# The inverse roots of the norms of x and the latents as a power of -1/2 on GpSimd

## What was changed

The sum of squares becomes a mean of squares through the scale of the squaring activation, which ScalarE does as before. The addition of epsilon and the inverse root are two small instructions on GpSimd, an addition and a power, where VectorE added and multiplied, ScalarE took the root and VectorE the reciprocal. GpSimd's program per block is then: x's root of block n+3, the low part of h of block n+2, the latents' root of block n; and behind every second block the weights as before. In the first stage the two roots stand ahead of GpSimd's subtraction for the weights. The norm of the sample tokens stays as it was.

```diff
     def square_x(act, n, b):
...
-        act.activation(x_junk[:], xt[:, b, :], ACT.Square, accum_out=x_stat[:, b:b + 1]).then_inc(x_squared, 1)
-
-    def x_variance(dve, n, b):
-        dve.wait_ge(x_squared, n + 1)
-        dve.tensor_scalar(x_stat[:, b:b + 1], x_stat[:, b:b + 1], 1.0 / D, EPS, ALU.mult, ALU.add).then_inc(x_var_ready, 1)
-
-    def x_rms(act, n, b):
-        act.wait_ge(x_var_ready, n + 1)
-        act.activation(x_stat[:, b:b + 1], x_stat[:, b:b + 1], ACT.Sqrt).then_inc(x_sd_ready, 1)
-
-    def x_rstd(dve, n, b):
-        dve.wait_ge(x_sd_ready, n + 1)
-        dve.reciprocal(rstd[:, bass.ds(n, 1)], x_stat[:, b:b + 1]).then_inc(rstd_ready, 1)
+        act.activation(x_junk[:], xt[:, b, :], ACT.Square, scale=D ** -0.5,
+                       accum_out=x_stat[:, b:b + 1]).then_inc(x_squared, 1)
+
+    def x_rstd(pool, n, b):
+        pool.wait_ge(x_squared, n + 1)
+        pool.tensor_tensor(x_stat[:, b:b + 1], x_stat[:, b:b + 1], epsilon[:, 0:1], ALU.add).then_inc(x_eps_added, 1)
+        pool.wait_ge(x_eps_added, n + 1)
+        pool.tensor_tensor(rstd[:, bass.ds(n, 1)], x_stat[:, b:b + 1], half[:, 0:1], ALU.pow).then_inc(rstd_ready, 1)
...
         def _(pool):
...
             pool.tensor_copy(mask_q[:], masks[:, 0, :])
             pool.tensor_copy(mask_k[:], masks[:, 1, :])
+            pool.wait_ge(half_set, 1)
+            for n in range(2):
+                x_rstd(pool, n, n)
             pool.wait_ge(wa_hi_ready, 1)
             pool.tensor_tensor(wa[1][:], wa_raw[:], wa[0][:].bitcast(F32), ALU.subtract).then_inc(wa_lo_ready, 1)
...
             def body(i):
                 for b in range(2):
                     n = 2 * i + b
-                    if exists(n + 3, NB):
-                        x_rms(act, n + 3, 1 - b)
                     act.wait_ge(z_done, n + 1)
...
                     if exists(n + 2, NB):
                         h_high(n + 2, b)
-                    act.wait_ge(var_ready, n + 1)
-                    act.activation(stat[:, b, :], stat[:, b, :], ACT.Sqrt).then_inc(sd_ready, 1)
...
+            def lat_root(n, b):
+                pool.wait_ge(ss_ready, n + 1)
+                pool.tensor_tensor(stat[:, b, :], stat[:, b, :], epsilon[:], ALU.add).then_inc(eps_added, 1)
+                pool.wait_ge(eps_added, n + 1)
+                pool.tensor_tensor(stat[:, b, :], stat[:, b, :], half[:], ALU.pow).then_inc(root_ready, 1)
+
             def body(i):
                 for b in range(2):
+                    if exists(2 * i + b + 3, NB):
+                        x_rstd(pool, 2 * i + b + 3, 1 - b)
                     if exists(2 * i + b + 2, NB):
                         h_low(2 * i + b + 2, b)
+                    lat_root(2 * i + b, b)
                 pool.wait_ge(wb_hi, i + 1)
                 pool.tensor_tensor(wb[1][:, ds(i, 1), :], wraw[:].unsqueeze(1), wb[0][:, ds(i, 1), :].bitcast(F32),
                                    ALU.subtract).then_inc(wb_lo, 1)
...
                     if exists(n + 3, NB):
-                        x_variance(dve, n + 3, 1 - b)
-                        x_rstd(dve, n + 3, 1 - b)
                         scale_x(dve, n + 3, 1 - b)
                     dve.wait_ge(ss_ready, n + 1)
-                    dve.tensor_scalar(stat[:, b, 0:1], stat[:, b, 0:1], 1.0 / QL, EPS, ALU.mult, ALU.add)
-                    dve.tensor_scalar(stat[:, b, 1:2], stat[:, b, 1:2], 1.0 / KVL, EPS, ALU.mult, ALU.add).then_inc(var_ready, 1)
-
...
-                    dve.wait_ge(sd_ready, n + 1)
-                    dve.reciprocal(stat[:, b, :], stat[:, b, :]).then_inc(step_done, 1)
-                    dve.wait_ge(step_done, 2 * n + 2)
+                    dve.wait_ge(root_ready, n + 1)
                     dve.scalar_tensor_tensor(out=lat[:, b, 0:QL], in0=z[:, 0:QL], scalar=stat[:, b, 0:1], in1=qn_w[:],
                                              op0=ALU.mult, op1=ALU.mult)
```

More of the change, by code:

```diff
@@ L133, in build @@
     rstd = keep("rstd", [P, NB], F32)
+    half = keep("minus_half", [P, 2], F32)
+    epsilon = keep("epsilon", [P, 2], F32)
     coef_a = keep("coef_a", [P, KC, NC], F32)
@@ L153, in build @@
     x_in = [stage_semaphore(nc, both_sems, "x_in0"), stage_semaphore(nc, both_sems, "x_in1")]
-    x_squared, x_var_ready, x_sd_ready, rstd_ready, x_scaled, mod_out = (
-        stage_semaphore(nc, both_sems, name)
-        for name in ("x_squared", "x_var_ready", "x_sd_ready", "rstd_ready", "x_scaled", "mod_out"))
+    x_squared, x_eps_added, rstd_ready, x_scaled, mod_out = (
+        stage_semaphore(nc, both_sems, name) for name in ("x_squared", "x_eps_added", "rstd_ready", "x_scaled", "mod_out"))
     def square_x(act, n, b):
@@ L215, in build @@
         ada_in = [sem(f"ada_in{k}") for k in range(NA)]
-        wa_in = sem("wa_in")
+        wa_in, half_set = sem("wa_in"), sem("half_set")
         c_turned, c_ready, vec_turned, vec_ready = sem("c_turned"), sem("c_ready"), sem("vec_turned"), sem("vec_ready")
@@ L262, in _ @@
                 square_x(act, n, n)
-            for n in range(2):
-                x_rms(act, n, n)
         @block.gpsimd
@@ L268, in _ @@
             pool.memset(ones[:], 1.0)
+            pool.memset(epsilon[:], EPS)
+            pool.memset(half[:], -0.5).then_inc(half_set, 1)
             for part in hs:
@@ L289, in _ @@
             dve.tensor_scalar(xs[:], xs[:], rstd_s[:], None, ALU.mult).then_inc(xs_scaled, 1)
[L290 to L293, removed]
             for n in range(2):
@@ L385, in build @@
             sem("x_turned"), sem("h_ready"), sem("h_hi"), sem("h_lo"))
-        z_done, ss_ready, var_ready, sd_ready, step_done = (
-            sem("z_done"), sem("ss_ready"), sem("var_ready"), sem("sd_ready"), sem("step_done"))
+        z_done, ss_ready, eps_added, root_ready, step_done = (
+            sem("z_done"), sem("ss_ready"), sem("eps_added"), sem("root_ready"), sem("step_done"))
         lat_ready, lat_turned, lat_kept = sem("lat_ready"), sem("lat_turned"), sem("lat_kept")
@@ L438, in body @@
                     if exists(n - 2, NB):
-                        act.wait_ge(var_ready, n - 1)
-                    act.activation(junk[:, b, 0:QL], ps_z[:, b, 0:QL], ACT.Square, accum_out=stat[:, b, 0:1])
-                    act.activation(junk[:, b, OFF_KV:OFF_KR], ps_z[:, b, OFF_KV:OFF_KR], ACT.Square,
+                        act.wait_ge(lat_ready, n - 1)
+                    act.activation(junk[:, b, 0:QL], ps_z[:, b, 0:QL], ACT.Square, scale=QL ** -0.5,
+                                   accum_out=stat[:, b, 0:1])
+                    act.activation(junk[:, b, OFF_KV:OFF_KR], ps_z[:, b, OFF_KV:OFF_KR], ACT.Square, scale=KVL ** -0.5,
                                    accum_out=stat[:, b, 1:2]).then_inc(ss_ready, 1)
@@ L456, in _ @@
             square_x(act, 2, 0)
-            x_rms(act, 2, 0)
             h_high(1, 1)
@@ L485, in _ @@
             h_low(0, 0)
+            x_rstd(pool, 2, 0)
             h_low(1, 1)
             load_weights(0)
-            peeled(pool, NP2, body)
+            peeled(pool, NP2, body, tail=2)
         @block.vector
@@ L522, in body @@
                                       ALU.mult).then_inc(step_done, 1)
-                    dve.wait_ge(step_done, 2 * n + 1)
+                    dve.wait_ge(step_done, n + 1)
                     dve.tensor_tensor(lat[:, b, OFF_KR:LA], lat[:, b, OFF_KR:LA], rot[:, b, :], ALU.add)
-                    dve.wait_ge(sd_ready, n + 1)
-                    dve.reciprocal(stat[:, b, :], stat[:, b, :]).then_inc(step_done, 1)
-                    dve.wait_ge(step_done, 2 * n + 2)
+                    dve.wait_ge(root_ready, n + 1)
                     dve.scalar_tensor_tensor(out=lat[:, b, 0:QL], in0=z[:, 0:QL], scalar=stat[:, b, 0:1], in1=qn_w[:],
@@ L533, in _ @@
             h_values(1, 1)
-            x_variance(dve, 2, 0)
-            x_rstd(dve, 2, 0)
             scale_x(dve, 2, 0)
```

## The program it belongs to

```python
def rmsnorm(x, w):
    xf = x.astype(jnp.float32)
    y = xf * lax.rsqrt(jnp.mean(xf * xf, axis=-1, keepdims=True) + EPS)
    return (y * w.astype(jnp.float32)).astype(x.dtype)

h = rmsnorm(x, norm_w) * (1 + scale[:, None, :]) + shift[:, None, :]
z = jnp.einsum('btd,de->bte', h, w_in)
q_lat = rmsnorm(z[..., OFF_Q:OFF_KV], q_norm_w)      # 256 columns
ckv = rmsnorm(z[..., OFF_KV:OFF_KR], kv_norm_w)      # 128 columns
kr = rope(z[..., OFF_KR:OFF_GA], pos)                # 32 columns
```

## The kernel as it stood

| what | value |
|---|---|
| median of 3 runs | 1623.87 us (1623.37 to 1627.15) |
| profiled execution, its own time | 1613.35 us |
| its span | 1611.7 us |
| busy PE, DVE, ACT, POOL | 92%, 49%, 40%, 31% |
| first h of the latent stage | 67.70 us |
| end of the last weight slice (POOL) | 198.77 us |
| first matmul of the stage behind | 200.41 us |
| POOL wa_lo in the first stage | 7.21 us from 50.58 us |
| DVE scaling of x, two blocks, in the first stage | 5.68 us from 53.32 us |

### Its profile

One profiled execution on the slowest core, in us unless ns is written; L12 is line 12 of the kernel. 1 busy time (PEld: TensorE's weight loads), 2 busy tenths in 40 slices (PEclk: granted clock), 3 DMA queues, 4 the chain that ended last, 5 costly groups with the idle time before them and its releaser, 6 DMA issues. The chain is left out here.

```text
span 1611.7 us, 24423 instructions
## 1 busy us (share of the span) xinstructions
PE 1485.6 (92%) x8584; PEld 1236.9 (77%) x8584; DVE 782.7 (49%) x1594; ACT 652.1 (40%) x1296; POOL 493.6 (31%) x423
## 2 busy tenths in 40 slices
PE   8787799999999689999999999999948999999997
PEld 1487689999998467777777777878727888888886
DVE  0588532223321677666676767674262333333333
ACT  0255321222110556565666666666631222222221
POOL 0356523232221524343443434343331111111100
PEclk9899899999999799999999999999958999999999
DMA  9333221111101200000000000000065134433310
GB/s 368 98 119 115 85 87 53 53 53 52 59 27 47 52 1 11 8 11 12 8 12 8 14 3 14 4 11 11 11 240 204 62 142 157 157 125 142 125 59 28
DMA packets 71502, 114.70 MB, mean 71 GB/s; under 512 B 33236, under 2 KB 50548, under 8 KB 69205
## 3 DMA queue, kind: packets, MB, share of 16 engines
q1 hardware_dynamic: 58782, 70.73, 13.6%
q0 software_dynamic: 3456, 27.26, 4.6%
q10 hardware_dynamic: 9168, 15.50, 2.7%
HBM read 90.95 MB, written 22.77 MB: 71 GB/s over the span
## 5 line engine op out<-in xcount | busy, mean ns | idle before, releaser
L1177 POOL TENSOR_TENSOR pt_lo<-pt,pt_hi 128x512 fp32r<-128x512 f32 (+2 forms) x160 | 171.2, 1070 | 262.3 <-ACT pt_hi L1082 262.0
L1081 ACT ACTIVATE pt<-att_ps_s 128x512 f32<-128x512 f32 (+1 forms) x320 | 170.4, 533 | 150.8 <-PE att_ps_s L1351 85.1
L1237 DVE TENSOR_REDUCE mx<-att_ps_p 128x1 f32<-128x512 f32 (+2 forms) x300 | 177.3, 607 | 91.2 <-PE att_ps_p L1321 71.1
L1082 ACT ACTIVATE pt_hi<-att_ps_s 128x512 fp32r<-128x512 f32 (+1 forms) x320 | 169.2, 529 | 0.0
L1248 DVE TENSOR_TENSOR pt_lo<-pt,pt_hi 128x512 fp32r<-128x512 f32 (+1 forms) x160 | 120.2, 751 | 92.8 <-ACT pt_hi L1082 91.0
L107 PE MATMUL mix_ps_u<-mix_h_hi,wb_hi 128*128 128x256 f32 x512 | 146.2, 285 | 0.0
L109 PE MATMUL mix_ps_u<-mix_h_hi,wb_lo 128*128 128x256 f32 x512 | 144.9, 283 | 0.0
L108 PE MATMUL mix_ps_u<-mix_h_lo,wb_hi 128*128 128x256 f32 x512 | 144.8, 283 | 0.0
L107 PE MATMUL att_ps_o<-pt_hi,v_hi 128*128 128x512 f32 (+1 forms) x320 | 126.9, 397 | 9.3 <-DVE pt_lo L1248 8.4
L1349 PE MATMUL att_ps_s<-q_hi,k_hi 97*128 97x512 f32 (+1 forms) x320 | 120.2, 376 | 1.6 <-issue 1.6
L107 PE MATMUL out_ps_y<-wo_hi,mixed_hi 128*128 128x512 f32 x256 | 118.8, 464 | 2.6 <-POOL mixed_lo L1938 2.6
(11 more groups left out here) (348 smaller groups left out, 3322.8 us busy)
## 6 DMA issues: line engine op xcount, KB each, us to landing
ada<-in_ada_w_dram SPq DMA_DIRECT2D x8, 1536.0 KB, 14.7
lat_x<-in_x_prompt_dram SPq DMA_DIRECT2D x16, 512.0 KB, 4.2
mix_x<-in_x_prompt_dram SPq DMA_DIRECT2D x16, 512.0 KB, 3.6
x_rows<-in_x_prompt_dram SPq DMA_DIRECT2D x16, 512.0 KB
out_dram<-y ACTq DMA_DIRECT2D x16, 512.0 KB, 2.7
lat_wraw<-in_w_in_dram POOLq DMA_DIRECT2D x8, 768.0 KB
gate_att_scratch<-gate_a SPq DMA_DIRECT2D x16, 256.0 KB, 2.0
pool_scratch<-mixed SPq DMA_DIRECT2D x32, 128.0 KB, 2.0
```

Of the source, the lines that this page charges most:

```text
L1081: act.activation(pt[:, k % 2, 0:n], ps_s[:, k % 2, 0:n], ACT.Exp, scale=SCALE)
L1082: act.activation(ph[0][:, k % 4, 0:n], ps_s[:, k % 2, 0:n], ACT.Exp, scale=SCALE).then_inc(exp_done, 1)
L1177: pool.tensor_tensor(ph[1][:, k % 4, 0:n], pt[:, k % 2, 0:n], ph[0][:, k % 4, 0:n].bitcast(F32), ALU.subtract).then_inc(p_lo_ready[1], 1)
L1237: dve.tensor_reduce(mx[:, I % 2, r, c:c + 1], chunk_bank(g, n)[:, 0:width], AX.X, ALU.max).then_inc(chunk_read, 1)
```

## Timing with the edit

Change in run time: +2.7%.

The changed kernel is slower. Ten executions of each gave 1661.82 us (median of all ten; they lay at 1656.63 to 1668.38 but for one execution of 2900.70 us, which the comparison leaves out) against 1615.97 us. The ratio without it is 1.0267, with a 95% interval of 1.0238 to 1.0296; on 1615.97 us that is 43 us more. The profiled execution took 1665.54 us, with a span of 1663.8 us.

What follows compares the result with a forecast made beforehand. A serial ring through VectorE, ScalarE and GpSimd was to bound the latent stage: about 18.8 us a pair against 14.81, 14 to 28 us over seven pairs. With about 2 us in the first stage, say plus 24: 1648 us, range 1634 to 1660.

Steps and rivals of the forecast that it cites:

- The main cause: Latent stage: GpSimd's program order puts the latents' root of block n behind block n+2's low part; VectorE waits for it.
- The ring that the sum was made of: Latent stage: h, high part, low part, root and scaling run serially, about 7.8 us a block, 16.9 us a pair.
- The collision of the scaling of x with the low part: Latent stage: x's scaling meets GpSimd's 2.40 us subtraction, so x comes late: about 18.8 us a pair instead of 16.9.
- The addition and the power: Small GpSimd instructions for the root in the latent stage, estimated at some 0.5 us together.
- The base of the sum: Latent stage before the change: two blocks taken as 14.81 us, from one latent scaling to the one two blocks on.
- The first stage: Modulation stage: the 7.21 us subtraction starts later, behind the roots, and holds the second scaling about 2 us longer.
- The gain: Per block, five small VectorE instructions, two ScalarE roots and a 0.4 us VectorE wait go: under 1 us.

## Looking back

### Why the prediction was right in its cause and too small in its sum

The prediction was slower by 24 us, within 10 to 36 us, on a median of 1623.87 us: 1648 us, within 1634 to 1660 us. Measured were 43 us more (ratio 1.0267, 1.0238 to 1.0296), outside its 10 to 36 us. That the ratio on the later median of 1615.97 us gives 1659 us, just inside the range, is luck: the start was 8 us lower.

**The main cause was named rightly, and the runs show it.** GpSimd takes its work in program order. The change put the inverse root that x's scaling needs behind a 3.44 us weight slice and the issue of a load, and the latents' inverse root behind the 2.4 us low part of h, and VectorE, which also works in order, waits for both: 49.9 us of waiting ahead of two groups of its instructions in the latent stage (the second stage, sixteen blocks), where 1.1 us stood before. That sum shows where VectorE waits and not what it costs; what the order costs is shown by moving it. When both roots were put ahead of that work, with the same instructions on GpSimd, the latent stage fell from 173.1 to 137.3 us (131.1 us before the change), 35.8 of the 42.0 us, and the kernel took 1624.06 us, 1.005 of the time before. With x's root alone put ahead the stage became 24.6 us shorter, with the latents' root alone 18.3 us; the two overlap, for either wait grows when the other is gone.

**The ring that the sum was made of is not the one that the trace shows.** The prediction added VectorE's h, ScalarE's high part, GpSimd's low part and root and VectorE's scaling to a serial ring of 7.8 us a block, and put two blocks, with the weight slice, at 16.9 us, or about 18.8 us with a collision, without a working for that last step. The measured 22.22 us from one start of TensorE's waiting transposes (130.99 us) to the next (153.21 us) are, each with the gap behind it: TensorE's transposes and 24 matmuls 8.48 us, ScalarE's squares and high part 1.76, GpSimd's low part 2.36, the latents' root 0.93, the weight slice 4.11, the issue of a load 0.63, x's root 1.11, VectorE's scaling 2.84. So TensorE's matmuls, which the sum left out, stand in this ring, and VectorE's h does not: h was done at 135.73 us, but ScalarE, in its order, first takes the squares of the latents that wait for those matmuls, and starts the high part at 140.09 us.

**The collision of the scaling of x with the low part was forecast and is there.** VectorE's scaling took 2.71 us next to GpSimd's low part and 0.75 us without it. When the low part was made to wait for the scaling, the stage became 10.4 us shorter. The collision itself is not new: before the change the scaling took 3.08 us next to the weight slice, and its busy time over the stage is 24.6 us in both kernels. New is that it stands in the ring behind the late root. The Trainium skill, page "SBUF — State Buffer", section "SBUF: two separate sides", says that VectorE and GpSimd share one pair of ports as an exclusive lock: of an instruction of VectorE that uses the pair and one of GpSimd, the one that starts first has it for the whole instruction, and the other blocks fully. The traces agree: the scaling ends 0.55 us after the low part (153.08 against 152.53 us), and also 0.55 us after the 3.44 us weight slice before the change (127.52 against 126.97 us) and after the 7.19 us subtraction of the first stage (62.08 against 61.53 us), however long GpSimd's instruction was.

**A term that was missing is TensorE's clock.** The forecast gave TensorE no time of its own and no slower clock. But x that comes late leaves TensorE idle for 7.27 us, and afterwards the eight transposes took 1.97 us instead of 1.04, and the matmuls started 0.35 us apart instead of 0.19 until about half of the 24 were done; the granted clock of 6.5 us of this stretch was 0.71 of 2.4 GHz, a part at 1.2 GHz and a part at 2.4. With 32 matmuls whose result nobody reads in the wait the clock stayed at 1.00, and a pair took 19.65 us instead of 21.55: 1.9 us a pair, 8.7 us of the stage. Over the latent stage TensorE's 576 matmuls were busy for 105.85 us before the change and 116.25 us after it. The kernel before could have shown it: it has 1.00 in the pair of 14.81 us that the prediction read, but 0.90 in three of the five pairs measured, and these took 16.3 to 16.4 us. The Trainium skill, page "TensorE: Matmul & The Clock Gate", section "What's actually happening", gives two clock states only, 1.2 and 2.4 GHz. The traces agree: the matmuls have two spacings, 0.35 and 0.19 us, and none between that lasts.

**The addition and the power were sized too small.** They were put at 0.5 us together. They take 0.90 us for the latents (0.20 and 0.70) and 0.95 us for x, with a hop of 0.19 us between, and 1.33 us where VectorE's scaling stands in the way. With a multiplication in place of the power a pair took 20.64 us, 0.9 us less, and the stage 7.8 us less.

**The base of the sum was one of the shortest pairs.** The pair of blocks that was read took 14.81 us, but the mean of five was 15.63 us. The forecast's 18.8 us a pair was 4.0 more than that one; the measured mean of 21.55 us is 5.9 more than the mean. Seven pairs of it are 41.5 us, and the latent stage became 42.0 us longer. The two missed terms, 1.9 and 0.9 us, make 18.8 into 21.6 us; that they close the sum so well is in part luck, for each was measured by itself and the 18.8 us come from another ring.

**The first stage** was put at about 2 us and became 3.1 us longer: GpSimd's 7.19 us subtraction starts at 54.34 instead of 50.58 us, and the second scaling of x, which needs 0.75 us, takes 7.67 us next to it and ends at 62.08 instead of 59.00 us.

**The gain did not appear.** The five small VectorE instructions and the roots on ScalarE are gone, and VectorE's busy time in the latent stage falls from 97.78 to 88.41 us, but VectorE only waits longer in their place. Even with both roots well placed the stage stays 6.2 us longer than before, and x's scaling, freed just as the weight slice starts, takes 3.81 us in every second block. TensorE's busy time is 109.14 us there, 3.3 us more than before, so a part of the 6.2 us goes that way too; the rest was not taken apart.

### What to carry to other kernels

When a small step moves to another engine, look at what stands ahead of it in that engine's program, and not at its own length: here roots of 0.9 us each made a stage of 131 us 42 us longer in their first place and 6 us in a better one. Put steps that others wait for ahead of long work nobody waits for yet, and follow the new ring through all engines, also through those that the change does not touch. And when an idle time of TensorE grows, look at the granted clock behind it: the work that follows can cost more than it did.

### What the runs showed that was not expected

On GpSimd a power on 128x2 took 0.70 us where a multiplication took 0.19 us.

The collision does not need a large instruction on VectorE: when the scaling had been moved out of the way, an addition on 128x32, 0.19 us long in the same place of the changed kernel, took 2.19 us next to the low part. It also works in the other direction: with the latents' root ahead of the low part GpSimd's power on two columns took 1.22 us instead of 0.70 while VectorE's scaling ran, and in the changed kernel the addition of epsilon that started at 152.50 us took 0.63 us instead of 0.20, up to the end of the scaling beside it.
